# Between the mixer and the up projection: x1 modulated by ScalarE as it leaves PSUM, token operands cut at 256, the second pair's first two products ahead

## The edit

ScalarE applies scale and shift while it copies the transposed x1 out of PSUM, in eight 128x128 pieces a block, so x1nT holds the modulated rows at once and h2_modulate is gone. The token operands that were cut at 384 tokens of 512 are cut at 256, and several of them, with the sums behind them, move ahead into the last steps of the mixer, their hi and lo parts lie in tiles of a_hi and a_lo that the last output projection has used up (s_wr). t3's first part is made by GpSimd earlier, its second part by VectorE. The gate columns of pair 1's weights are loaded a second time into a tile of their own (early_gate) and split early, and TensorE takes both pairs' first two products before the other five of each. The last block's transposes go between the first two products of pair 1. Waits that count products or weight splits of pairs 0 and 1 go through product_no and split_no; the hunks that only do so are left out.

```diff
--- before.py
+++ after.py
@@ -227,10 +227,10 @@
 EARLY, MIDDLE, LATE = (0, 256), (256, 384), (384, 512)
-MOST = (0, 384)
-TOKEN_SPLITS = [("b11", 0), ("b11", 1), ("b21", 0), ("b21", 1), ("t1", MOST), ("t2", MOST), ("t1", LATE),
-                ("t2", LATE), ("t4", MOST), ("t4", LATE), ("b22", MOST), ("b22", LATE), ("t3", MOST),
-                ("t3", LATE)]
+REST = (256, 512)
+TOKEN_SPLITS = [("b11", 0), ("b11", 1), ("b21", 0), ("b21", 1), ("t1", EARLY), ("t2", EARLY), ("t4", EARLY),
+                ("t1", REST), ("t2", REST), ("t4", REST), ("b22", EARLY), ("b22", REST), ("t3", EARLY),
+                ("t3", REST)]
 N_SPLITS = len(TOKEN_SPLITS)
...
@@ -252,6 +252,21 @@
 WEIGHT_SPLITS = ("a1", "s12", "a22", "s34")
+early_gate = big[:, 19, :]
+def product_no(p, n):
+    if isinstance(p, int) and p == 0:
+        return (0, 1, 2, 5, 6, 7, 8, 9)[n]
+    return p * PRODUCTS + n
+def split_no(p, n):
+    if isinstance(p, int) and p == 0:
+        return (0, 1, 3, 4, 5)[n]
+    if isinstance(p, int) and p == 1 and n == 1:
+        return 2
+    return p * 4 + n
...
@@ -499,6 +515,8 @@
     load_pair(0, 0)
+    sp.dma_start(early_gate.rearrange("p (k n) -> p k n", k=KT),
+                 w_up2[:, P:2 * P].rearrange("(k p) n -> p k n", p=P)).then_inc(s_eg, 16)
     for b in range(NB):
...
@@ -617,6 +635,11 @@
         b = i - 2
+        if b == NB - 1:
+            c0, c1 = EARLY
+            pool.wait_ge(s_t1, 1)
+            b12 = x1nT[:, 0:4, 512 + c0:512 + c1]
+            pool.tensor_tensor(b12, x1nT[:, 4:8, 512 + c0:512 + c1], b12, ALU.subtract).then_inc(s_t3, 1)
         if b >= 0:
...
@@ -644,17 +667,13 @@
         else:
-            pool.wait_ge(s_ul, (p - 1) * 4 + 4)
+            pool.wait_ge(s_ul, split_no(p - 1, 4))
         pool.wait_ge(s_us, p * 2 + 1)
         pool.tensor_tensor(s34[:, 0:512], a12, s12[:, 512:1024], ALU.subtract).then_inc(s_uq, 1)
         pool.wait_ge(s_uq, p * 2 + 2)
         pool.tensor_tensor(s34[:, 512:1024], a11, a21, ALU.subtract).then_inc(s_us, 1)
     weight_sums(0, 0, first=True)
-    for n, (c0, c1) in enumerate((MOST, LATE)):
-        pool.wait_ge(s_t1, n + 2)
-        b12 = x1nT[:, 0:4, 512 + c0:512 + c1]
-        pool.tensor_tensor(b12, x1nT[:, 4:8, 512 + c0:512 + c1], b12, ALU.subtract).then_inc(s_t3, 1)
     weight_sums(1, 1)
...
@@ -838,21 +857,22 @@
         if b >= 1:
-            act.wait_ge(s_mq, b)
-        act.activation(junk[0], bank(out_bank(b), 2), ACT.Square, accum_out=st[:, 16 + b:17 + b])\
+            act.wait_ge(s_q2, b)
+        act.activation(junk, bank(out_bank(b), 2), ACT.Square, accum_out=st[:, 16 + b:17 + b])\
             .then_inc(s_mq, 1)
     def x1_squares(b):
         act.wait_ge(s_mx, b + 1)
-        if b >= 1:
-            act.wait_ge(s_q2, b)
-        act.activation(junk[1], xr[:, b % 2, :], ACT.Square, accum_out=st[:, 32 + b:33 + b]).then_inc(s_q2, 1)
+        act.wait_ge(s_mq, b + 1)
+        act.activation(junk, xr[:, b % 2, :], ACT.Square, accum_out=st[:, 32 + b:33 + b]).then_inc(s_q2, 1)
     def x1_evacuate(b):
         act.wait_ge(s_T2, b + 1)
-        act.activation(x1nT[:, :, b * P:(b + 1) * P],
-                       bank(4 if b == NB - 1 else 2, 2).rearrange("p (k t) -> p k t", k=KT), ACT.Copy)\
-            .then_inc(s_e2, 1)
+        src = bank(5 if b == NB - 1 else 2, 2)
+        for k in range(KT):
+            ins = act.activation(x1nT[:, k, b * P:(b + 1) * P], src[:, k * P:(k + 1) * P], ACT.Identity,
+                                 scale=modc[:, 24 + k:25 + k], bias=modc[:, 16 + k:17 + k])
+        ins.then_inc(s_e2, 1)
...
@@ -867,6 +887,23 @@
         decay_exp(i, 0)
+    def token_hi(n):
+        name, part = TOKEN_SPLITS[n]
+        if n == 0:
+            act.wait_ge(s_yo, NB)
+            act.wait_ge(s_cb, NB)
+        if name in ("t1", "t2", "t4"):
+            act.wait_ge({"t1": s_t1, "t2": s_t2, "t4": s_t4}[name], 1 if part == EARLY else 3)
+            if part == EARLY:
+                act.wait_ge(s_wr, {"t1": 2, "t2": 4, "t4": 6}[name])
+        elif name == "b22" and part == EARLY:
+            act.wait_ge(s_wu, U_OUT + NB)
+        elif name == "t3":
+            act.wait_ge(s_t3, 1 if part == EARLY else 2)
+        act.activation(token_part(token_op(name)[0], part), token_part(token_source(name), part), ACT.Copy)\
+            .then_inc(s_bh, 1)
...
@@ -888,11 +925,15 @@
             act.activation(by_tile(ring(w_hi, U_OUT + i - 1)), by_tile(bank(2, 2)), ACT.Copy).then_inc(s_mh, 1)
+        if i == NB:
+            token_hi(0)
         if i == 1:
             for k in range(6, KT):
                 w_out_hi(k)
         if i == NB:
             mixed_squares(i - 2)
+            for n in range(1, 4):
+                token_hi(n)
         if i >= 2:
...
@@ -971,31 +998,36 @@
+    def early_gate_hi(half):
+        act.wait_ge(s_eg, 16)
+        act.wait_ge(s_up, product_no(0, 1 + half))
+        part = slice(half * 512, (half + 1) * 512)
+        act.activation(w_hi[:, 1, part], early_gate[:, part], ACT.Copy).then_inc(s_uh if half else s_gh, 1)
     weight_hi(0, 0, "a1")
-    act.wait_ge(s_mT, NB)
-    act.wait_ge(s_yo, NB)
-    act.wait_ge(s_cb, NB)
-    for n in range(4):
-        token_hi(n)
+    token_hi(4)
     x1_evacuate(NB - 2)
     mixed_squares(NB - 1)
-    token_hi(4)
+    token_hi(5)
+    early_gate_hi(0)
     x1_squares(NB - 1)
-    token_hi(5)
+    token_hi(6)
+    early_gate_hi(1)
     weight_hi(0, 0, "s12")
     x1_evacuate(NB - 1)
-    for n in range(6, 10):
-        token_hi(n)
+    token_hi(7)
+    token_hi(8)
+    act.wait_ge(s_bl, TOKEN_SPLITS.index(("t1", REST)) + 1)
+    copy_product(0, 0, 0, first=True)
+    token_hi(9)
     weight_hi(0, 0, "a22")
-    for n in range(10, 12):
-        token_hi(n)
+    token_hi(10)
+    token_hi(11)
     weight_hi(0, 0, "s34")
-    act.wait_ge(s_bl, TOKEN_SPLITS.index(("t1", LATE)) + 1)
-    copy_product(0, 0, 0, first=True)
-    for n in range(12, 14):
-        token_hi(n)
     copy_product(0, 0, 1, first=True)
-    weight_hi(1, 1, "a1")
+    token_hi(12)
+    token_hi(13)
     copy_product(0, 0, 2, first=True)
...
@@ -1408,22 +1440,24 @@
-    def h2_modulate(blocks, c0, c1):
-        dve.wait_ge(s_e2, blocks)
-        for k in range(KT):
-            modulate(x1nT, k, 1, c0, c1 - c0, s_h2)
-    def token_sums(n, part):
-        c0, c1 = part
+    def token_sum(name, n):
+        c0, c1 = (EARLY, MIDDLE, LATE)[n]
         b11, b12 = x1nT[:, 0:4, c0:c1], x1nT[:, 0:4, 512 + c0:512 + c1]
         b21, b22 = x1nT[:, 4:8, c0:c1], x1nT[:, 4:8, 512 + c0:512 + c1]
-        dve.wait_ge(s_h2, KT * (n + 2))
-        dve.tensor_tensor(t1_sum[:, :, c0:c1], b12, b11, ALU.subtract).then_inc(s_t1, 1)
-        dve.wait_ge(s_t1, n + 1)
-        dve.tensor_tensor(b11, b22, t1_sum[:, :, c0:c1], ALU.subtract).then_inc(s_t2, 1)
-        dve.wait_ge(s_t2, n + 1)
-        dve.tensor_tensor(b21, b21, b11, ALU.subtract).then_inc(s_t4, 1)
+        if name == "t1":
+            dve.wait_ge(s_e2, NB - 2 + n)
+            dve.tensor_tensor(t1_sum[:, :, c0:c1], b12, b11, ALU.subtract).then_inc(s_t1, 1)
+        elif name == "t2":
+            dve.wait_ge(s_t1, n + 1)
+            if n == 0:
+                dve.wait_ge(s_bl, 2)
+            dve.tensor_tensor(b11, b22, t1_sum[:, :, c0:c1], ALU.subtract).then_inc(s_t2, 1)
+        else:
+            dve.wait_ge(s_t2, n + 1)
+            if n == 0:
+                dve.wait_ge(s_bl, 4)
+            dve.tensor_tensor(b21, b21, b11, ALU.subtract).then_inc(s_t4, 1)
...
@@ -1457,6 +1491,9 @@
                               ALU.subtract).then_inc(s_ml, 1)
+        if i == NB:
+            token_sum("t1", 0)
+            token_lo(0)
         if i == 1:
...
@@ -1493,44 +1533,55 @@
             ins.then_inc(s_my, 1)
-        if i == NB - 1:
-            h2_modulate(4, 0, 512)
+    def early_gate_lo(half):
+        dve.wait_ge(s_uh if half else s_gh, split_no(1, 1) if half else 1)
+        part = slice(half * 512, (half + 1) * 512)
+        dve.tensor_tensor(w_lo[:, 1, part], early_gate[:, part], w_hi[:, 1, part].bitcast(f32), ALU.subtract)\
+            .then_inc(s_ul if half else s_gl, 1)
     weight_lo(0, 0, "a1")
-    for n in range(4):
-        token_lo(n)
-    h2_modulate(NB - 2, 512, 768)
-    token_sums(0, EARLY)
-    h2_modulate(NB - 1, 768, 896)
-    token_sums(1, MIDDLE)
+    token_lo(3)
+    token_sum("t2", 0)
+    token_sum("t4", 0)
+    token_lo(4)
     mixed_norm(NB - 1)
     residual(NB - 1)
-    token_lo(4)
+    early_gate_lo(0)
+    for name in ("t1", "t2", "t4"):
+        token_sum(name, 1)
+    early_gate_lo(1)
     normalise_x1(NB - 1)
     token_lo(5)
+    token_lo(6)
     weight_lo(0, 0, "s12")
-    h2_modulate(NB, 896, 1024)
-    token_sums(2, LATE)
-    for n in range(6, 10):
-        token_lo(n)
+    token_sum("t1", 2)
+    token_sum("t2", 2)
+    token_lo(7)
+    token_lo(8)
+    token_sum("t4", 2)
+    token_lo(9)
     weight_lo(0, 0, "a22")
-    for n in range(10, 12):
-        token_lo(n)
+    token_lo(10)
+    token_lo(11)
```

(74 more changed lines are left out.)

## What the kernel has to compute

```python
mixed = jnp.concatenate([attn, ssm], axis=-1) @ w_out[l]
x = x + gate1 * rms_norm(mixed, post_mix_w[l])

h = rms_norm(x, pre_ffn_w[l]) * (1.0 + scale2) + shift2
u = causal_dwconv(h @ w_up[l], ffn_conv_w[l], ffn_conv_b[l])      # w_up: 1024 x 5632
u_gate, u_val = jnp.split(u, 2, axis=-1)
f = (jax.nn.gelu(u_gate, approximate=True) * u_val) @ w_down[l]
x = x + gate2 * rms_norm(f, post_ffn_w[l])
```

## The kernel as it stood

| | |
|---|---|
| time, median of 3 runs | 1216.62 us (1215.96 to 1217.79) |
| the profiled execution's own time, its span | 1217.46 us, 1215.7 us |
| busy, share of the span: PE, DVE, ACT, POOL | 93%, 66%, 41%, 17% |
| mean granted TensorE clock | 0.977 of full |
| granted clock, 515 to 520 us, 520 to 525, 525 to 540, 540 to 550 | 1.00, 0.54, 0.50, 0.61 |
| PE busy in 500 to 515 us, 515 to 560, 560 to 600 | 15.00, 16.15, 39.05 us |

### Its profile

One profiled execution on the slowest core, in us unless ns is written; L12 is line 12 of the kernel. 1 busy time (PEld: TensorE's weight loads), 2 busy tenths in 40 slices (PEclk: granted clock), 3 DMA queues, 4 the chain that ended last, 5 costly groups with the idle time before them and its releaser, 6 DMA issues.

```text
span 1215.7 us, 14640 instructions
## 1 busy us (share of the span) xinstructions
PE 1136.2 (93%) x5308; PEld 923.1 (76%) x5308; DVE 800.7 (66%) x923; ACT 498.1 (41%) x743; POOL 212.6 (17%) x205
## 2 busy tenths in 40 slices
PE   3699999999989999918999999999999999999996
PEld 2678777777857787716888888888888888888885
DVE  5768666675377656796887787877878643333356
ACT  3621244445442333335444454444444523242251
POOL 2100000000022232144333333333333000000003
PEclk9899999999989999959999999999999999999999
DMA  9979210011132111003322223222231254444355
GB/s 331 322 246 320 68 35 19 18 35 36 45 112 70 51 54 53 35 17 104 105 70 86 86 69 104 69 86 82 73 104 50 106 200 145 155 139 155 127 208 202
DMA packets 107303, 133.48 MB, mean 110 GB/s; under 512 B 13884, under 2 KB 73853, under 8 KB 107261
## 3 DMA queue, kind: packets, MB, share of 16 engines
q1 hardware_dynamic: 106941, 131.86, 32.8%
q0 software_dynamic: 320, 1.06, 0.3%
HBM read 112.97 MB, written 19.94 MB: 109 GB/s over the span
## 4 chain that ended last, share of the span: by engine, by line
PE 85%; DVE 8%; DMA 3%; ACT 1%; issue 1%; SPq 1%; POOL 1%; DVEq 0%; ACTq 0%; POOLq 0%
PE ps L1701 40%; PE ps L2007 33%; PE ps L1767 2%; PE ps L1740 2%; PE ps L1754 1%; PE ps L1973 1%; DVE big L1185 1%; PE ps L1806 1%; DVE big L1129 1%; DMA raw<-in_w_in_dram 1%; PE ps L1844 1%; DMA scratch<-in_rel_bias_dram 1%; DVE a_lo L1433 1%; PE ps L1895 1%; DMA out_dram<-raw 1%
## 5 line engine op out<-in xcount | busy, mean ns | idle before, releaser
L1701 PE MATMUL ps<-a_hi,w_hi 128*128 128x512 f32 x416 | 143.0, 425 | 10.1 <-DVE a_lo L1189 8.2
L1701 PE MATMUL ps<-w_hi,a_hi 128*128 128x512 f32 x352 | 137.2, 390 | 1.7 <-DVE w_lo L1175 1.4
L1701 PE MATMUL ps<-w_lo,a_hi 128*128 128x512 f32 x352 | 137.0, 389 | 0.0
L1585 DVE TENSOR_TENSOR a_lo<-big,a_hi 128x1024 fp32r<-128x1024 f32 x42 | 51.4, 1225 | 130.0 <-ACT a_hi L1040 130.0
L1701 PE MATMUL ps<-w_hi,a_lo 128*128 128x512 f32 x352 | 136.9, 389 | 0.0
L1701 PE MATMUL ps<-a_lo,w_hi 128*128 128x512 f32 x416 | 130.6, 395 | 0.0
L1701 PE MATMUL ps<-a_hi,w_lo 128*128 128x512 f32 x416 | 129.5, 393 | 0.0
L1539 DVE SCALAR_TENSOR_TENSOR big<-big,cols 128x1023 f32<-128x1023 f32 x44 | 70.2, 1595 | 45.6 <-ACT big L960 33.6
L1040 ACT ACTIVATE a_hi<-big 128x1024 fp32r<-128x1024 f32 x42 | 44.4, 1059 | 135.6 <-PE ps L1701 135.4
L1701 PEld LDWEIGHTS ps<-a_hi,w_hi 128*128 128x128 f32 x416 | 72.9, 191 | 28.7 <-issue 18.2
L951 ACT ACTIVATE scratch<-ps 128x512 f32<-128x512 f32 x88 | 52.2, 593 | 101.0 <-PE ps L2007 101.0
(11 more groups left out here) (233 smaller groups left out, 2322.7 us busy)
## 6 DMA issues: line engine op xcount, KB each, us to landing
big<-in_w_ada_dram SPq DMA_DIRECT2D x24, 1024.0 KB, 8.8
big<-ffn_hidden SPq DMA_DIRECT2D x44, 512.0 KB, 3.4
raw<-in_w_up_dram SPq DMA_DIRECT2D x22, 512.0 KB, 5.0
big<-in_w_up_dram SPq DMA_DIRECT2D x22, 512.0 KB, 4.6
ffn_hidden<-big SPq DMA_DIRECT2D x22, 512.0 KB, 2.6
raw<-in_w_down_dram SPq DMA_DIRECT2D x22, 512.0 KB, 4.6
raw<-in_w_in_dram SPq DMA_DIRECT2D x14, 512.0 KB, 3.9
big<-in_x_dram SPq DMA_DIRECT2D x8, 512.0 KB, 3.3
```

What stands on the lines that cost most here:

```text
L1585: dve.tensor_tensor(a_lo[:, e, :], f_ring[:, q % 4, :], a_hi[:, e, :].bitcast(f32), ALU.subtract).then_inc(s_fl, 1)
L1701: mm = pe.matmul(out, lhs_of[a], rhs_of(b, j), start=first and p == 0, stop=last and p == 2)
```

## Timing with the edit

Change in run time: -0.48%.

The changed kernel takes 1212.35 us (median; 1211.07 to 1212.67) beside 1216.84 us for the kernel before, run in the same series: a ratio of 0.9952, 95% interval 0.9935 to 0.9968. That is faster by 0.5% (0.4% by the two medians), but above the range that was given, and the gain is 4.5 us where about 12 us were forecast. A sixth execution of the changed kernel took 1309.94 us at a mean granted clock of 0.836 in place of 0.98, and is left out. The profiled execution took 1212.67 us, its span is 1210.9 us.

A forecast was written before the change was run, and what follows sets the result against it. TensorE was taken to bound the kernel; 29.8 us of waits and 1.6 us of half clock would become 19.3 us, a gain of about 12 us less half a microsecond for ScalarE: 1205.0 us, range 1201.0 to 1209.5.

The forecast's parts named there:

- the holes would be filled: First hole after the mixer's last output product: the second pair's first two products, some 5.4 us, fill it with the transposes.
- the normalised last block: TensorE's wait for this block after the mixer's last output product: 13.1 us before, about 1 us forecast.
- the third product's operands: TensorE's wait for the third up-projection product's token operands: 12.8 us before, about 6 us forecast.
- the later token operands: TensorE's waits among the token operands after the third product's: 2 us forecast.
- behind the load: New TensorE wait for the second pair's weights: load of 5.3 us, two GpSimd sums and split halves, about 8.3 us.
- TensorE's waits are a list from which entries can be struck: Mixer's end to the second pair's start: 29.8 us of waits and 1.6 us of half clock become 19.3 us.
- the wait of 3.9 us: TensorE's wait for the second pair's weights before the change, counted among 29.8 us of waits.
- the last token operand would be split 12 us earlier: Before the second pair's load: the last token operand is split some 12 us earlier than at 553.5 us.
- as a rest, into one wait: In the about 6 us wait for the third product's operands: 3.5 us chain, the rest VectorE contention with GpSimd's weight sums.
- ScalarE's price: Modulated copies out of PSUM: 0.28 us for each of eight pieces, 2.2 us a block, mostly hidden by the mixer loop.
- The danger that the prediction named as the way to a slower kernel: Decay exponentials delayed up to 1.2 us in each of seven mixer blocks, plus a larger second-pair weight wait: 1220 us.
- The half clock: TensorE products at half clock behind the wait for the second pair's weights: 2 us forecast, 1.6 us before.

## Review

### Why the gain was less than half of what was forecast

**The main cause.** The kernel's end was tied to the issue of one load, the raw weights of the second pair of up-projection tiles, which wait until the last token operand is split, because they go into the tiles that those operands are made from. From that issue to the end it took 662.2 us in the kernel before and 662.2 us in the changed one. The change brought the issue forward by 4.8 us, from 553.48 to 548.70 us, and the span went from 1215.7 to 1210.9 us, by the same 4.8 us. The prediction had it some 12 us earlier, and its gain of about 12 us was this step. What kept the last token operand from coming that early is GpSimd's arithmetic beside VectorE: with GpSimd's sums cut to one column the load was issued 6.6 us sooner and the kernel took 1206.1 us, a ratio to the kernel before of 0.9912 (0.9896 to 0.9929) against 0.9952 (0.9935 to 0.9968) for the changed one. That the 662.2 us came out the same is in part chance: pair 1's fourth product began 0.9 us sooner after the issue, and the rest from there took 0.9 us longer.

**That TensorE stood still there and that the holes would be filled: right, and worth nothing by itself.** TensorE did 12.8 us of work in 520 to 540 us in place of 2.0. But with pair 1's two products put back behind pair 0's and the extra load and split left out, the kernel took 1209.5 us, not more than the changed kernel's 1212.4 us. The forecast waits were nearly right where the prediction named them: 1.45 us for the normalised last block (about 1), 5.75 for the third product's operands (about 6), none among the later token operands (2), 7.4 behind the load (about 8.3). It left out two others, 2.8 us in the last output projection and 3.0 us ahead of pair 1's fourth product.

**That TensorE's waits are a list from which entries can be struck: wrong behind the load.** The prediction took 516.4 us for the end of the mixer's last output product and the wait of 3.9 us for one at pair 1's start. The trace shows the end of pair 0's first two products at 516.4 us, and the wait of 3.9 us stands ahead of pair 0's last product. Two paths of about equal length led from the load to pair 1's fourth product. One was TensorE's own: pair 0's last product and pair 1's first three, 12.6 us from start to end in the kernel before (560.95 to 573.56 us). Pair 0's last product hung on the load because ScalarE makes a copy for it only behind the split of pair 1's first weights. The other path ran through VectorE and ScalarE, each in the order of its program: pair 1's weight splits, only then pair 0's second gate half, its taps and its gelu, and behind the gelu the copy of pair 1's first product that the fourth product waits for. In the kernel before this copy was made at 572.93 to 573.51 us and the product began at 573.56 us: the copy came at the last moment, so no wait was recorded, and the second path could not be seen in the list of waits. The change took three products out of the first path, the last of pair 0 among them. The second stayed, and the fourth product began 19.2 us after the load's issue in place of 20.1, with the new wait of 3.0 us for ScalarE's copy. Doing pair 0's gate taps and gelu ahead of the splits, in the time in which both engines stand idle for the load, took that wait away: 1208.0 us, and 659.4 us from the load to the end. With the two products put back behind pair 0's, the kernel took 1209.7 us with the same move and 1209.5 us without it; there the split of pair 1's first weights stood behind the gelu and began some 1.5 us after the load had landed, so this does not show what the move is worth on its own.

**That the last token operand would be split 12 us earlier: the step that failed.** It came 4.8 us earlier. The profiled execution had by then lost 1.7 us before the mixer's last gated block was reached (493.69 against 491.97 us), a spread that kernels with the same instructions up to there also show. Reckoned from that block it came 6.5 us earlier. What held it is VectorE beside GpSimd. The prediction named this contention and put 2.5 us of it, as a rest, into one wait. Four groups of VectorE instructions on the chain took 11.4 us beside GpSimd and 5.1 us when GpSimd's sums were cut to one column, and the load was then issued 6.6 us sooner, about 1.1 us of them because the last output projection kept the full clock. One of these was new: GpSimd's first part of t3, moved to stand beside the normalisation of block 6, which took 2.82 us. TensorE's transposes waited 2.8 us for it in the middle of the last output projection, and the projection went on at 1.2 GHz: the granted clock was 0.50 from 514 to 516 us. Moving this one instruction behind the weight sums gave 1211.1 us, not to be told from the changed kernel, because VectorE's row was the chain there too and another of its instructions then took 2.82 us in place of 0.68.

The Trainium skill's page "SBUF — State Buffer" (section "SBUF: two separate sides") describes a port pair that VectorE and GpSimd hold exclusively, for a whole instruction, where VectorE has two SBUF inputs or works in a two-port mode. For the normalisation the trace agrees: GpSimd's instruction of 2.34 us began 0.08 us ahead of it, the normalisation ended 0.56 us after that instruction had, and alone it takes 0.75 us.

**ScalarE's price: right in kind, too small, and hidden.** The prediction estimated 0.28 us a piece and 2.2 us a block; eight pieces took 2.91 us, 0.36 us a piece. In the mixer loop this cost nothing: from the norm of block 1 to that of block 7 it was 118.93 us before and 118.92 us after. In the last step it cost TensorE 0.3 us. The danger that the prediction named as the way to a slower kernel, the decay exponentials delayed in every block, did not show. The Trainium skill's page "ScalarE: Activation LUTs" (section "Rules for kernel authors") budgets about 0.3 us an instruction and 0.83 ns an element, by which an estimate would be 0.41 us for 128 elements; a single record is 0.44 to 0.49 us long, but back to back they overlap, and a piece cost 0.36 us.

**The half clock: under-priced.** The prediction allowed 2 us of it, behind one wait. The changed kernel has four waits of 2.8 us and more in place of three, and the granted clock was at its lower level, 1.2 GHz, behind each of them: 0.50 from 514 to 516 us, 534 to 540, 558 to 564 and 568 to 570. TensorE's busy time rose by 4.6 us for the same number of matmuls, beside 9.5 us of waits saved. This is how the 4.8 us come out on TensorE's side. Most of it did not lengthen the kernel by itself, since the end follows the load. Two parts did. The half clock in the last output projection held VectorE's chain back by some 1.1 us: in two kernels with the same instructions up to the load, TensorE waited 2.8 us there, and the load was issued 53.1 us after GpSimd's first step for the norm of the mixer's last gated block in the execution in which the clock stayed at 1.00, and 54.1 us after it in the one in which the clock fell to 0.55. And the stretch from pair 1's fourth product to the end, which began at half clock, was 0.9 us longer than before.

### What to carry to other kernels

Before counting a filled hole as gain, find the event that the work behind the hole starts from (here a load that waits for a buffer) and measure from it to the end. Here a hole filled ahead of the event was worth nothing by itself; what helped was to move the event (6.6 us) or to shorten the chain behind it (2.8 us). An engine that gets its input at the very moment it needs it shows no wait, so when work is taken ahead of such a point, ask what else arrives there, and what stands in the order of the other engines behind something that has not been loaded yet. Where VectorE is the chain, GpSimd's arithmetic beside it is priced on all of VectorE's instructions that it meets, and moving it along the chain saves little (here 1.0 us).

### What the runs showed of the hardware

A normalisation of 128x1024 fp32 on VectorE (tensor by scalar) took 0.75 us alone and 2.82 us beside a GpSimd subtraction of 2.34 us; a subtraction of two tensors took 1.22 us alone and 2.28 us beside GpSimd's sums. In ScalarE, eight 128x128 pieces with scale and shift took 2.91 us, the same tile in one copy 1.03 us. Behind a wait of 2.78 us TensorE went on at the lower clock level, 1.2 GHz (0.50 from 514 to 516 us), behind one of 1.45 us at full, 2.4 GHz (1.00 from 528 to 530 us). The length of the wait alone does not tell: with the two products put back in turn TensorE waited 2.75 us at the same place, and in the profiled execution the clock stayed at 1.00 from 510 to 520 us; in another kernel with the same instructions up to there it fell to 0.55 behind a wait of 2.76 us.
